# Wide expert turns turned back by VectorE, and weights laid out in 16 KB runs

**Profile.** The page is one execution under the profiler, slowest core; times in us unless marked ns, Lnnn a source line. Parts: engine busy times, 40 slices in busy tenths (PEclk is TensorE's granted clock), DMA queues, the critical chain, the costliest instruction groups (busy, mean ns, idle before and its releaser), DMA issues.

```text
span 2197.8 us, 38029 instructions
## 1 busy us (share of the span) xinstructions
PE 2147.9 (98%) x15351; PEld 1686.5 (77%) x15351; DVE 875.7 (40%) x2521; ACT 477.8 (22%) x1311; POOL 435.1 (20%) x556
## 2 busy tenths in 40 slices
PE   8999899999998899999999999999999999999998
PEld 4555566666666777888899999998788778878876
DVE  4656655555566322333323333233323323333332
ACT  3333544554454000000111111110010000000000
POOL 2000000000001332233333343222222222122210
PEclk9999999999999799999999999999999999999999
DMA  4000500000005877888889999999999999999991
GB/s 169 30 1 1 176 11 30 32 30 17 24 30 192 272 246 259 289 293 276 313 292 312 309 327 326 312 320 340 345 337 319 342 350 314 334 349 328 320 337 39
DMA packets 219729, 491.51 MB, mean 224 GB/s; under 512 B 31248, under 2 KB 35068, under 8 KB 219376
## 3 DMA queue, kind: packets, MB, share of 16 engines
q1 hardware_dynamic: 194416, 449.31, 57.1%
q0 software_dynamic: 23520, 39.60, 7.7%
q10 hardware_dynamic: 1616, 0.14, 0.1%
HBM read 464.23 MB, written 29.23 MB: 225 GB/s over the span
## 4 chain that ended last, share of the span: by engine, by line
PE 66%; issue 0%; DVE 0%; DMA 0%; POOL 0%; ACT 0%; POOLq 0%
PE gu_bank L2221 44%; PE ya_bank L2279 14%; PE ya_bank L2251 6%; PE yb_bank L2292 1%; PE xa_bank L2233 0%; PE ya_bank L2268 0%; DMA x_rows<-ffn_rows,first_tab 0%; POOL out_y L1937 0%; DVE hidden L2055 0%; DVE g_sig L2052 0%; DVE g_in L2043 0%; PE xb_bank L2202 0%; DVE u_in L2046 0%; PE yb_bank L2238 0%; POOL x_rows L1924 0%
## 5 line engine op out<-in xcount | busy, mean ns | idle before, releaser
L2221 PEld LDWEIGHTS gu_bank<-xT,ring_head 128*128 128x128 f32 x4096 | 488.3, 192 | 4.6 <-issue 4.5
L2221 PE MATMUL gu_bank<-xT,ring_head 128*128 128x128 f32 (+8 forms) x4096 | 491.0, 282 | 0.7 <-issue 0.7
L2221 PEld LDWEIGHTS gu_bank<-xT,ring 128*128 128x128 f32 x4096 | 478.9, 191 | 6.3 <-issue 6.3
L2221 PE MATMUL gu_bank<-xT,ring 128*128 128x128 f32 (+8 forms) x4096 | 481.3, 280 | 0.0
L2043 DVE TENSOR_SCALAR g_in<-gu_bank,bias_cur 128x128 f32<-128x128 f32 (+10 forms) x256 | 91.8, 359 | 650.4 <-PE gu_bank L2221 650.0
L1989 ACT ACTIVATE sig<-g_in 128x128 f32<-128x128 f32 (+10 forms) x256 | 80.9, 316 | 831.0 <-DVE g_in L2043 830.9
L1872 POOL DMA_INDIRECT x_rows<-ffn_rows,from_quarter x139 | 154.6, 1112 | 353.2 <-DVE xT L2112 308.2
L2279 PE MATMUL ya_bank<-ring,hidden 128*128 128x512 f32 x352 | 152.9, 592 | 0.0
L2279 PE MATMUL ya_bank<-ring_head,hidden 128*128 128x512 f32 x352 | 152.9, 592 | 0.0
L1844 POOL DMA_DIRECT2D tab_q<-slot_table x124 | 73.9, 615 | 295.1 <-issue 295.1
L590 PE MATMUL proj_bank<-w_in_sb,normT 128*128 128x512 f32 (+3 forms) x384 | 129.7, 492 | 0.0
(11 more groups left out here) (375 smaller groups left out, 2475.2 us busy)
## 6 DMA issues: line engine op xcount, KB each, us to landing
ring_head<-in_w_gate SPq DMA_DIRECT2D x32, 2048.0 KB, 10.5
ring_head<-in_w_up SPq DMA_DIRECT2D x32, 2048.0 KB, 15.6
ring<-in_w_down SPq DMA_DIRECT2D x32, 2048.0 KB, 11.9
ring<-in_w_gate SPq DMA_DIRECT2D x32, 2048.0 KB, 10.0
ring<-in_w_up SPq DMA_DIRECT2D x32, 2048.0 KB, 15.4
ring_head<-in_w_down SPq DMA_DIRECT2D x32, 2048.0 KB, 12.7
b_row<-in_b_down SPq DMA_DIRECT2D x32, 512.0 KB, 14.4
xt<-in_x SPq DMA_DIRECT2D x8, 512.0 KB, 3.8
```

The costliest lines, as they stand in the source:

```text
L2221: last = nc.tensor.matmul(gu_bank[:, f % 2, i * 256:i * 256 + width], w[:, k, c * P:(c + 1) * P], xT[:, k, 0:width], start=(k == 0), stop= ...
```

**Starting point.**

| what | value |
|---|---|
| time, median of 3 runs | 2201.79 us (2200.73 to 2202.43) |
| the profiled execution's own time | 2199.66 us |
| its span | 2197.8 us |
| TensorE busy (matmul) | 2147.9 us, 98% |
| VectorE, ScalarE, GpSimd busy | 875.7, 477.8, 435.1 us |
| moved by DMA | 491.51 MB, mean 224 GB/s |
| experts' part, first matmul of gate/up to the end | 734.85 us to 2197.8 us |

**Task.**

```python
def clamped_swiglu(g, u):
    g = jnp.minimum(g, 7.0)
    u = jnp.clip(u, -7.0, 7.0)
    return (u + 1.0) * (g * jax.nn.sigmoid(1.702 * g))

# for each expert e, on the rows xb of the tokens that chose it
g = xb @ w_gate[e] + b_gate[e]          # w_gate, w_up: 1024 x 1024
u = xb @ w_up[e] + b_up[e]
y = clamped_swiglu(g, u) @ w_down[e] + b_down[e]
# y times the token's gate is added to the token's row of the output
```

**Change tried.** The down product of all wide turns (over 128 slots) is computed turned. ScalarE adds the bias while it copies each chunk out of PSUM, VectorE transposes the result back in blocks of 32 x 32 and multiplies it by the gates, and GpSimd adds it in quarter rows, one indirect DMA for each 32 slots. For this the host orders the columns of `w_down`, and the narrow turns read them through a strided view. The host also lays out every weight piece so that each partition's share is one run of 16 KB. The router's table for the first turn holds only token numbers.

```diff
 def load(at, c, e):                                   # SyncE
     if c < 4:
-        dst, src = piece(s), gate_up_part(io, c, e).rearrange("one (p k) n -> p (one k) n", p=P)
+        src = gate_up_part(io, c, e)
     else:
-        dst = down_part(at, c - 4)
-        src = io["w_down"][bass.ds(e, 1), (c - 4) * HF:(c - 3) * HF, :].rearrange("one (k p) n -> p (one k) n", p=P)
-    sp.dma_start(dst, src).then_inc(w_here[s], 16)
+        src = io["w_down"][bass.ds(e, 1), c - 4]
+    sp.dma_start(piece(s).rearrange("p k n -> p (k n)"), src.rearrange("one p n -> p (one n)")).then_inc(w_here[s], 16)
...
+def out_columns(w, h):
+    return w.rearrange("p (c m) -> p c m", c=DC)[:, :, h * (P // 2):(h + 1) * (P // 2)]
...
 def down_turned(at):                                  # TensorE; now for every wide turn
     for c in range(DC):
-        if c >= 2:
-            pe.wait_ge(yt_out, talls(at) * DC + c - 1)
+        if wides(at) or c >= 2:
+            pe.wait_ge(yt_out, wides(at) * DC + c - 1)
         for k in range(FC):
...
         last.then_inc(yt_done, 1)
-        if c:
-            turn_back(at, c - 1)
...
 def down(b, at, more):                                # TensorE; now for narrow turns only
     for h in range(2):
-        last = nc.tensor.matmul(ya_bank[:, h, :], hidden[:, k, 0:P], w[:, k % 4, h * 512:(h + 1) * 512],
+        last = nc.tensor.matmul(ya_bank[:, h, :], hidden[:, k, 0:P], out_columns(w[:, k % 4, :], h),
                                 start=(k == 0), stop=(k == FC - 1))
...
-    if wide(at):
-        n = parts(WIDTHS[at])
-        q, c = P // n, D // n
-        for k in range(FC):
-            w = down_part(at, k // 4)
-            for j in range(n):
-                last = nc.tensor.matmul(yb_bank[j * q:(j + 1) * q, 0:c], hidden[:, k, P:P + q],
...
+def chunks_out(at):                                   # ScalarE, wide turns
+    if wides(at):
+        act.wait_ge(y_turned, wides(at))
+    else:
+        act.wait_ge(y_cleared, 1)
+    for c in range(DC):
+        act.wait_ge(yt_done, wides(at) * DC + c + 1)
+        nc.scalar.activation(yT[:, c, 0:WIDTHS[at]], ya_bank[:, c % 2, 0:WIDTHS[at]], ACT.Identity,
+                             bias=bias_cur[:, 2 * FC + c:2 * FC + c + 1]).then_inc(yt_out, 1)
...
+def rows_back(at):                                    # VectorE, wide turns
+    n = groups(at)
+    dve.wait_ge(yt_out, (wides(at) + 1) * DC)
+    dve.wait_ge(added, added_to(at))
+    v.transpose(y_quarters[:, 0:n, :].rearrange("p b (i c) -> p c b i", c=DC),
+                yT[:, :, 0:n * SUB].rearrange("p c (b j) -> p c b j", j=SUB)).then_inc(y_turned, 1)
+    dve.wait_ge(y_turned, wides(at) + 1)
+    dve.wait_ge(indexed, at + 1)
+    v.tensor_tensor(y_quarters[:, 0:n, :], y_quarters[:, 0:n, :],
+                    tab_q[:, at % 3, 0:n, 1].bitcast(F32).unsqueeze(2).to_broadcast([P, n, QW]),
+                    ALU.mult).then_inc(y_scaled, 1)
...
 def bias_rows(b, at, loads, more):                    # VectorE, narrow turns
-    v.tensor_tensor(y_rows[:, c], ya_bank[:, h, :], b_row[:, i, c], ALU.add).then_inc(biased, 1)
+    v.tensor_tensor(y_rows[:, c].rearrange("p (m c) -> p m c", c=DC),
+                    ya_bank[:, h, :].rearrange("p (c m) -> p m c", c=DC),
+                    b_row[:, i, c].rearrange("p (m c) -> p m c", c=DC), ALU.add).then_inc(biased, 1)
...
 def add(b):                                           # GpSimd, wide turns
+        for g in range(n):
+            to = from_quarter[:, i, g:g + 1] if g < n - 1 else to_last[:, i:i + 1]
+            pool.indirect_dma_start(
+                out=io["acc"].rearrange("r (a c) -> (r a) c", a=QUARTERS),
+                out_offset=bass.IndirectOffsetOnAxis(ap=to, axis=0),
+                in_=y_quarters[:, g, :], in_offset=None, bounds_check=quarter_row_last,
+                oob_is_err=True, compute_op=ALU.add).then_inc(added, 16)
...
 # the router's table for the first turn
-    nc.tensor.matmul(mla_bank[:, 0:3], hot[:, r, 0:P], first_rows[:, r, :], start=(r == 0),
+    nc.tensor.matmul(mla_bank[:, 0:1], hot[:, r, 0:P], token_f[:, r:r + 1], start=(r == 0),
                      stop=False, skip_group_check=True)
-    for c in (0, 64):
-        last = nc.tensor.matmul(mla_bank[c:c + 64, 4:7], hot[:, r, P:WMAX], first_rows[:, r, :],
-                                start=False, stop=False, skip_group_check=True)
+    last = nc.tensor.matmul(mla_bank[0:WMAX - P, 1:2], hot[:, r, P:WMAX], token_f[:, r:r + 1],
+                            start=False, stop=False, skip_group_check=True)
...
 # the host
+    inputs["w_down"] = np.asarray(inputs["w_down"]).reshape(1, E, FF, P, DC).transpose(0, 1, 2, 4, 3).reshape(1, E, FF, D)
+    for name in ("w_gate", "w_up"):
+        inputs[name] = np.asarray(inputs[name]).reshape(1, E, P, DC, 2, HF).transpose(0, 1, 4, 2, 3, 5).reshape(1, E, 2, P, DC * HF)
+    inputs["w_down"] = np.asarray(inputs["w_down"]).reshape(1, E, 2, FC // 2, P, D).transpose(0, 1, 2, 4, 3, 5)\
+        .reshape(1, E, 2, P, FC // 2 * D)
```

More of the change, by code:

```diff
@@ L916, in _ @@
                                 sp.wait_ge(dve_T_done, 2 * TILES * UNITS)
-                            sp.dma_start(keep["ring_head"][:, c],
-                                         gate_up_part(io, c, e).rearrange("one (p k) n -> p (one k) n", p=P))\
+                            sp.dma_start(keep["ring_head"][:, c].rearrange("p k n -> p (k n)"),
+                                         gate_up_part(io, c, e).rearrange("one p n -> p (one n)"))\
                                 .then_inc(keep["w_here"][c], 16)
@@ L1122, in slots @@
                     v.tensor_copy(slot_i[:, r % 2, :], slot_all[:, r, :]).then_inc(slots_ready, 1)
-                    v.tensor_scalar(gate_all[:, r, :], gates[:], gate_sum[:], None, ALU.mult)
                 def first_slots(a, b):
                     n = b - a
-                    near, low, here, gate = (spare[:, 64 + 32 * i:64 + 32 * i + TOPK * n] for i in range(4))
+                    near, low, here = (spare[:, 64 + 32 * i:64 + 32 * i + TOPK * n] for i in range(3))
                     link(v.tensor_scalar(near, slot_all[:, a:b, :].rearrange("p r k -> p (r k)"), first_base[:], None, ALU.add))
@@ L1131, in first_slots @@
                     link(v.scalar_tensor_tensor(here, low, WMAX + 0.5, low, ALU.is_lt, ALU.mult))
[L1132 to L1135, removed]
+                    link(v.tensor_reduce(first_pos[:, a:b], here.rearrange("p (r k) -> p r k", k=TOPK), AX.X, ALU.add))
                     for r in range(a, b):
@@ L1141, in first_table @@
                     dve.wait_ge(table_done, 1)
[L1142 to L1147, removed]
+                    v.tensor_copy(keep["first_tab"][:], mla_bank[:, 0:2])
                 def rank_experts():
@@ L1598, in wides @@
     return sum(wide(a) for a in range(at))
[L1601 to L1613, removed]
 def groups(at):
@@ L1623, in groups_to, with added_to, tabs_to @@
     return sum(groups(a) for a in range(1, at + 1))
+def added_to(at):
+    return sum(16 * groups(a) if wide(a) else 16 for a in range(at))
+def tabs_to(at):
+    return sum(16 * QUARTERS if wide(a) else 16 * (QUARTERS + 1) for a in range(at))
 def gate_up_part(io, c, e):
     half, which = divmod(c, 2)
-    return io[("w_gate", "w_up")[which]][bass.ds(e, 1), :, half * HF:(half + 1) * HF]
+    return io[("w_gate", "w_up")[which]][bass.ds(e, 1), half]
+def out_columns(w, h):
+    return w.rearrange("p (c m) -> p c m", c=DC)[:, :, h * (P // 2):(h + 1) * (P // 2)]
 def ring_slot(at, c):
@@ L1727, in experts, with narrows @@
         ya_done = m.sem("ya_done")
-        yb_done = m.sem("yb_done")
         y_out = m.sem("y_out")
-        yb_out = m.sem("yb_out")
         yt_done = m.sem("yt_done")
         yt_out = m.sem("yt_out")
-        yr_half = m.sem("yr_half")
-        yt_zero = m.sem("yt_zero")
+        y_turned = m.sem("y_turned")
+        y_cleared = m.sem("y_cleared")
+        y_scaled = m.sem("y_scaled")
         b_here = [m.sem(f"b_here{i}") for i in range(2)]
         biased = m.sem("biased_e")
-        biased_b = m.sem("biased_b")
         added = m.sem("added")
-        added_b = m.sem("added_b")
         added_low = m.sem("added_low")
         halved = m.sem("halved")
[L1743 to L1749, removed]
+        def narrows(at):
+            return at - wides(at)
         def piece(s):
@@ L1813, in _ @@
                             load(at, c, e)
-                        if c == 3:
-                            load_bias(at, at, e)
-                sp.wait_ge(added, 16 * TURNS)
+                        if c == 3 and not wide(at):
+                            load_bias(at, e)
+                sp.wait_ge(added, added_to(TURNS))
                 sp.wait_ge(added_low, 16)
@@ L1836, in _ @@
                 row_last = pool.to_reg(SEQ + TRASH - 1)
-                part_last = {n: pool.to_reg((SEQ + TRASH) * n - 1) for n in (8, 4, 2)}
+                half_last = pool.to_reg((SEQ + TRASH) * 2 - 1)
```

(114 more changed lines are left out.)

125 lines of the change are left out of this document (38 added, 87 removed).

**Outcome.** Change in run time: -0.77%.

The changed kernel takes 2184.74 us (median; 2184.13 to 2185.94), against 2201.37 us for the kernel before on the same chip: 0.9923 of its time, 95% interval 0.9911 to 0.9935, some 17 us. The profiled execution took 2184.96 us, its span is 2183.3 us. The profiled execution of before lies 1.7 us under the median of before, so the two traces differ by 14.7 us only.

A forecast was written before the change was run, and what follows sets the result against it. TensorE was taken to bound the whole expert part. From 2201.8 us, 8.9 us for transposes, 5 us for the six widest turns and 1 us for the router's table gave 2187 us, 8 times in 10 between 2181 and 2196 us.

The forecast's parts named there:

- smaller first table: Router, ahead of the experts: the smaller first table takes an estimated 1 us off the path to the first gather.
- TensorE bounds the expert part: Whole expert part: TensorE is always busy, so a turn gets shorter only by TensorE work that goes away.
- Nine turns lose 81 TensorE transposes: Nine turns 130 to 140 wide: each loses nine TensorE transposes at 0.11 us, 8.9 us in all.
- The six widest turns gain 5 us: Six turns 148 to 176 wide: down products fall from 110.8 us to 105.2 us plus 0.6 us waits, 5 us gained.
- 0.6 us put down for waits on the last chunk of `hidden`: Turned down products of the six widest turns: waits on the last hidden chunk cost about 0.6 us.
- The pieces' 16 KB runs bring nothing: Weight loads: the layout in 16 KB runs gains nothing, as TensorE doesn't wait for weights.
- VectorE's transpose and scaling: Behind a turn's end: some 5 us, done before TensorE needs the third gate/up chunk, 7 to 9 us in.
- GpSimd's five or six adds a turn: Wide turns: GpSimd's five or six adds fit into its idle time.
- the strided operand of the narrow turns: Narrow turns' down product: the strided moving operand should keep 13.73 us.
- The prediction's rival: Narrow turns: 16 KB runs 10% slower make them DMA bound, 44.2 instead of 42.3 us each, about 2219 us; slower: 0.07.

**Why the prediction held, and where a step of it failed.**

The main cause of the measured gain of 17 us (2201.37 to 2184.74 us, ratio 0.9923) is TensorE time that went away in the expert turns: 14.3 us of it by the traces (5.15 us in the six widest turns, 9.12 us in the nine others). Ahead of the experts the new layout of the weights gave about 3 us more, as ScalarE's wait for a store fell from 3.12 to 0.43 us, and the kernel's end became 1.5 us longer. The forecast, 2187 us between 2181 and 2196, held, but one of its steps was wrong, one was mis-sized, and one term was right by two errors. That it came so near is in part luck: the 3 us of the layout, which it lacked, stand against 0.75 us too much for the router's smaller first table and the 1.5 us at the end.

- TensorE bounds the expert part, and only TensorE work that goes away shortens it: shown. The narrow turns take 685.46 us before and after, to the hundredth, though the DMA engines went from 94% to 88% busy there.
- Nine turns lose 81 TensorE transposes at 0.11 us, 8.9 us: shown. The nine turns became 9.12 us shorter; with these transposes put back alone they became 9.01 us longer. 0.2 us of the 9.12 us belong to the next point.
- The six widest turns gain 5 us when the down product is computed turned: the sum is right, 5.15 us, and with the old matmuls put back alone they lose 4.93 us. Two of its terms were off. The down products take 106.6 us and not 105.8 us, as a turn's down product takes 0.23 to 0.36 us longer than as many records of its gate/up, 1.8 us in all and not the 0.6 us put down for waits on the last chunk of `hidden`. The trace shows this wait: TensorE's weight load stands idle for it 0.24 to 0.29 us a turn, 1.6 us in the six turns. And gate/up after the old group, which ran in parts of the array, was 0.18 to 0.20 us longer than its matmuls need; without that group six gate/up stretches give 1.1 us (0.9 us of it in the six turns, 0.2 us in the first of the nine). The prediction did not have that term. The Trainium skill, "TensorEngine Tiling (Array Packing)", Key Properties, says that a change of the tiling mode drains TensorE. The traces agree: gate/up at 172 wide takes 37.53 us behind such a group, 37.33 us without it, and 37.53 us again where the group was put back.
- "The pieces' 16 KB runs bring nothing, as TensorE doesn't wait for weights": this step failed. The layout of the weights in 16 KB runs is worth about 3 us: put into the kernel before alone it gave 0.9987 of the time (2.9 us), and taken out of the changed kernel alone it cost 3.3 us. TensorE indeed never waits for weights among the experts, where the layout moved nothing. But the first four pieces are loaded while the router still works, and a store waits behind them in their queue: that of the normed rows, whose buffer ScalarE needs for the last tile's norm, and with it the routing and the first gather. ScalarE's wait for it is 3.1 to 4.9 us in the three traces where these pieces come in short runs and the buffer is shared, and 0.4 to 1.9 us in the four with long runs. With only these four pieces in short runs the kernel took 2189.95 us, the wait was 4.9 us, and the experts ran as in the changed kernel. With all pieces in short runs and a separate buffer for the last tile's rows the wait was gone and the time was 2184.04 us. The mistake was to judge the DMA change by the stretch in which most of the weights move, and not to ask which other transfers share the queue where the change also acts. The Trainium skill, "DMA: Bandwidth & Descriptors", Queues, rings and completion order, says that each DMA engine takes the descriptors of a ring in order, though a later one may finish its write before an earlier one. The trace of the kernel before agrees that the store comes behind the pieces: these 512 KB took 15.3 us from issue to landing, where the shortest such store took 2.6 us, and they landed 1.3 us behind the fourth piece.
- The smaller first table was put at 1 us: mis-sized. From the last tile's ranking matmuls to the first gate/up it is 19.12 us before (715.73 to 734.85) and 18.87 us after (714.29 to 733.16): 0.25 us. The other traces scatter around that, 19.04 us with the old table and 18.59 to 18.95 us with the small one, and no run put the old table back alone.
- VectorE's transpose and scaling, some 5 us, end before TensorE needs the third gate/up chunk: shown. They took 2.52 + 1.49 us at 132 wide, and VectorE had read the PSUM half that TensorE needs 2.0 us before that. GpSimd's five or six adds a turn and the strided operand of the narrow turns cost nothing in the turns either: a narrow turn's down product stays at 13.73 us.
- The end of the kernel had no term. From the first half of the last result to the end of the span it takes 16.9 us instead of 15.4 us; the cause stays open.
- The prediction's rival, 16 KB runs that move 10% fewer bytes per second so that the DMA engines bound the narrow turns, didn't happen. While the first pieces come in (688 to 708 us), the rate was 403 GB/s with 16 KB runs and 382 with 2 KB runs; over all eight traces it was 390 to 403 with long runs there and 350 to 382 with short ones.

What stays open is the exact size of the layout's share. What runs ahead of it scatters too: the router's matmuls of the last tile begin between 709.3 and 711.9 us in the eight traces, and the wait itself differs by 1.5 to 1.8 us among kernels with the same runs there. By the ratios the layout gave 2.9 us (0.9 to 5.1 us by the interval) in the kernel before and 3.3 us in the changed one, where the intervals with and without it overlap, while short runs for the first four pieces alone cost 6.6 us. So the 3 us rest on ratios and on one wait in each trace.

**What to carry to other kernels.**

Where one engine is busy without a gap, count what leaves that engine and check that the new work of the others ends before their next deadline; such a sum came within 0.4 us here (14.3 us measured, 13.9 us forecast), though two errors in it cancelled. A change of a DMA's layout has to be followed to every place where that DMA is issued, also to those ahead of the busy stretch: what queues behind it, and who waits for that. And a buffer that is freed by a store deserves a look: here a second buffer for one tile gave as much, within the noise, as a new layout of all the weights.

**What the runs showed of the hardware that was not expected.**

- The issue of a 2 MB load blocked its queue for up to 7.4 us where earlier pieces were still on their way and the runs were 2 KB, and for 0.33 us with 16 KB runs, under the same load.
- A gate/up stretch that follows matmuls in parts of the array takes 0.18 to 0.20 us longer than one that follows full ones, six times out of six, and again six times out of six where such matmuls were put back.
- VectorE's transpose in 32 x 32 blocks took 2.51 us on average for 1280 float32 values a partition, and a multiplication of the same size 1.49 us.
